# Hybrid decoder block: normalising and tap sums on GpSimd, tap scaling on ScalarE

## What was changed

VectorE's addition of the sink, its four multiplications of the probabilities by the reciprocals, and its two tap operations per channel block are taken out. GpSimd adds the sink, multiplies the four heads' probabilities by the reciprocals in one operation, and adds two scaled taps. ScalarE writes these taps, each scaled by its weight, into two new buffers. GpSimd now walks `conv_order` too and issues the weight loads between this work.

```diff
--- before.py
+++ after.py
@@ -176,12 +176,15 @@
         za = Alloc(base["Z"], Z)
         qrot = za.get(BF16, [8, MW])
         assert za.cur <= base["Z"] + 3 * D * 4
+        tap1 = za.get(F32, [MW])
+        assert za.cur <= base["Z"] + 3 * D * 4
         za.cur = base["Z"] + 3 * D * 4
         cs = [za.get(F32, [512]) for _ in range(2)]
         chbuf = [za.get(F32, [T + 4]) for _ in range(2)]
         cacc = [za.get(F32, [MW]) for _ in range(2)]
         prob = [za.get(BF16, [512]) for _ in range(3)]
         pdp = [za.get(BF16, [2, 512]) for _ in range(2)]
+        tap0 = za.get(F32, [MW])
         ga = Alloc(base["G"], G)
         ln_g = ga.get(F32, [D])
         ln_b = ga.get(F32, [D])
@@ -236,6 +239,8 @@
         conv_step = signal("conv_step")
         attn_step = signal("attn_step")
         expd = signal("expd")
+        sink_in = signal("sink_in")
+        prob_ready = signal("prob_ready")
         ln_step = signal("ln_step")
         sd_ready = signal("sd_ready")
         normed = signal("normed")
@@ -424,7 +429,7 @@
                 p, i = STEPS[u][s]
                 nq = queries(i)[1]
                 b = begin((u, "PT", s), PTB)
-                pe.wait_ge(attn_step.s, attn_step.at((u, s, "prob")))
+                pe.wait_ge(prob_ready.s, prob_ready.at((u, s)))
                 pT = ps[:, b, :].bitcast(BF16)
                 for g in range(4):
                     ins = pe.transpose(pT[:, g * nq:(g + 1) * nq], prob[s % 3][0:nq, g * 128:(g + 1) * 128], ident[0:nq, 0:nq])
@@ -571,13 +576,14 @@
                 nq = queries(i)[1]
                 sl = s % 2
                 bs = [banks.of((u, "S", s, kv))[0] for kv in range(2)]
-                act.wait_ge(attn_step.s, attn_step.at((u, s, "sc")))
+                act.wait_ge(attn_step.s, attn_step.at((u, s, "negc")))
                 for g in range(4):
                     b, cj = bs[g // 2], g % 2
                     ins = act.activation(out=prob[s % 3][0:nq, g * 128:(g + 1) * 128], in_=ps[0:nq, b, cj * 128:(cj + 1) * 128],
                                          func=AF.Exp, bias=anegc[sl][0:nq, g:g + 1], scale=0.125, accum_out=arsum[sl][0:nq, g:g + 1])
                     if cj == 1:
                         ins.then_inc(free[b], 1)
+                act.wait_ge(sink_in.s, sink_in.at((u, s)))
                 act.activation(out=aesc[sl][0:nq, :], in_=asc[sl][0:nq, :], func=AF.Exp).then_inc(expd.s, expd.up((u, s)))
 
             def attn_out(u, s):
@@ -671,7 +677,13 @@
                             taken(act, (u, "B", a - 2, len(BT[u]) - 1))
                         c0 = 2 if u else 0
                         act.activation(out=cacc[a % 2][:, c0:MW], in_=chbuf[a % 2][:, c0 + 2:MW + 2], func=AF.Copy,
-                                       scale=scw[:, 3 * a + 2:3 * a + 3]).then_inc(tapped.s, tapped.up((u, a)))
+                                       scale=scw[:, 3 * a + 2:3 * a + 3])
+                        if a:
+                            act.wait_ge(conv_step.s, conv_step.at((u, a - 1, 0)))
+                        act.activation(out=tap1[:, c0:MW], in_=chbuf[a % 2][:, c0 + 1:MW + 1], func=AF.Copy,
+                                       scale=scw[:, 3 * a + 1:3 * a + 2]).then_inc(tapped.s, tapped.up((u, a, 1)))
+                        act.activation(out=tap0[:, c0:MW], in_=chbuf[a % 2][:, c0:MW], func=AF.Copy,
+                                       scale=scw[:, 3 * a:3 * a + 1]).then_inc(tapped.s, tapped.up((u, a, 0)))
                 if u == 0:
                     act.activation(out=kc_, in_=krot[:, (NB + 1) * 128:(NB + 2) * 128], func=AF.Copy)
                     act.activation(out=vc, in_=v[:, NB + 1, :], func=AF.Copy).then_inc(kept.s, kept.up("kv"))
@@ -740,9 +752,6 @@
                 dve.wait_ge(attn_step.s, attn_step.at((u, s, "max")))
                 dve.scalar_tensor_tensor(out=anegc[sl][0:nq, :], in0=amx[sl][0:nq, :], scalar=-0.125, in1=nsink[0:nq, 4 * p:4 * p + 4],
                                          op0=ALU.mult, op1=ALU.min).then_inc(attn_step.s, attn_step.up((u, s, "negc")))
-                dve.wait_ge(attn_step.s, attn_step.at((u, s, "negc")))
-                dve.tensor_tensor(out=asc[sl][0:nq, :], in0=sinkp[0:nq, 4 * p:4 * p + 4], in1=anegc[sl][0:nq, :], op=ALU.add).then_inc(
-                    attn_step.s, attn_step.up((u, s, "sc")))
 
             def probabilities(u, s):
                 p, i = STEPS[u][s]
@@ -753,11 +762,6 @@
                     attn_step.s, attn_step.up((u, s, "den")))
                 dve.wait_ge(attn_step.s, attn_step.at((u, s, "den")))
                 dve.reciprocal(out=arden[sl][0:nq, :], in_=aden[sl][0:nq, :]).then_inc(attn_step.s, attn_step.up((u, s, "rden")))
-                dve.wait_ge(attn_step.s, attn_step.at((u, s, "rden")))
-                for g in range(4):
-                    pg = prob[s % 3][0:nq, g * 128:(g + 1) * 128]
-                    ins = dve.tensor_scalar(out=pg, in0=pg, scalar1=arden[sl][0:nq, g:g + 1], scalar2=None, op0=ALU.mult)
-                ins.then_inc(attn_step.s, attn_step.up((u, s, "prob")))
 
             def split(u, s):
                 p, i = STEPS[u][s]
@@ -832,16 +836,6 @@
                         b = landed(dve, (u, "H", a, t))
                         dve.tensor_tensor(out=cb[:, t0 - 252:t0 - 252 + n], in0=ps[:, b, 0:n], in1=cs[k % 2][:, 0:n], op=ALU.mult).then_inc(
                             free[b], 1)
-                        if t == len(CT[u]) - 1:
-                            c0 = 2 if u else 0
-                            dve.wait_ge(tapped.s, tapped.at((u, a)))
-                            dve.scalar_tensor_tensor(out=ca[:, c0:MW], in0=cb[:, c0 + 1:MW + 1], scalar=scw[:, 3 * a + 1:3 * a + 2],
-                                                     in1=ca[:, c0:MW], op0=ALU.mult, op1=ALU.add).then_inc(
-                                conv_step.s, conv_step.up((u, a, 1)))
-                            dve.wait_ge(conv_step.s, conv_step.at((u, a, 1)))
-                            dve.scalar_tensor_tensor(out=ca[:, c0:MW], in0=cb[:, c0:MW], scalar=scw[:, 3 * a:3 * a + 1],
-                                                     in1=ca[:, c0:MW], op0=ALU.mult, op1=ALU.add).then_inc(
-                                conv_step.s, conv_step.up((u, a, 0)))
                     elif kind == "B":
                         t0, n = BT[u][t]
                         if t == 0:
@@ -958,6 +952,32 @@
                 taken(pool, key)
                 pool.tensor_tensor(out=dst, in0=rt0[k % 2][:, 0:n], in1=swp[k % 2][:, 0:n], op=ALU.add).then_inc(rot.s, rot.up(key))
 
+            def sink_shift(u, s):
+                p, i = STEPS[u][s]
+                nq = queries(i)[1]
+                feed((u, "S", s, 1))
+                pool.wait_ge(attn_step.s, attn_step.at((u, s, "negc")))
+                pool.tensor_tensor(out=asc[s % 2][0:nq, :], in0=sinkp[0:nq, 4 * p:4 * p + 4], in1=anegc[s % 2][0:nq, :], op=ALU.add).then_inc(
+                    sink_in.s, sink_in.up((u, s)))
+
+            def normalise(u, s):
+                p, i = STEPS[u][s]
+                nq = queries(i)[1]
+                pool.wait_ge(attn_step.s, attn_step.at((u, s, "rden")))
+                ps_ = prob[s % 3][0:nq, :].rearrange("p (a b) -> p a b", a=4)
+                pool.tensor_tensor(out=ps_, in0=ps_, in1=arden[s % 2][0:nq, :].unsqueeze(2).broadcast_to([nq, 4, 128]),
+                                   op=ALU.mult).then_inc(prob_ready.s, prob_ready.up((u, s)))
+
+            def taps(u, a):
+                c0 = 2 if u else 0
+                feed((u, "H", a, len(CT[u]) - 1))
+                for k, tap in ((1, tap1), (0, tap0)):
+                    pool.wait_ge(tapped.s, tapped.at((u, a, k)))
+                    if k == 0:
+                        pool.wait_ge(conv_step.s, conv_step.at((u, a, 1)))
+                    pool.tensor_tensor(out=cacc[a % 2][:, c0:MW], in0=cacc[a % 2][:, c0:MW], in1=tap[:, c0:MW], op=ALU.add).then_inc(
+                        conv_step.s, conv_step.up((u, a, k)))
+
             def shift(u, key, r, group):
                 nr = 2 if r == HALO else 128
                 feed(group)
@@ -984,6 +1004,17 @@
                     elif kind == "q":
                         t0, n = QT[u][t]
                         rope_sum(u, ("q", j, t), qrot[:, j, t0 - 254:t0 - 254 + n], n)
+                if u == 0:
+                    pool.wait_ge(const_in[3].s, 16)
+                ns = len(STEPS[u])
+                for kind, a, t in conv_order(u):
+                    if kind == "slot":
+                        if a < ns:
+                            sink_shift(u, a)
+                        if 0 <= a - 1 < ns:
+                            normalise(u, a - 1)
+                    elif kind == "H" and t == len(CT[u]) - 1:
+                        taps(u, a)
                 for i in range(2):
                     pool.wait_ge(lnp_in[i].s, lnp_in[i].at((u, 1)))
                 for kind, n, r in out_order(u):
```

## The program it belongs to

```python
def reference(x, w_in, attn_sinks, short_conv_w, w_out, ln1_g, ln1_b, ffn_w_up, ffn_conv_w, ffn_w_down, ln2_g, ln2_b):
    # x (2, 8192, 2048) f32; split points 1024 | 128 | 128 | 1024 | 1024 | 1024
    proj = x @ w_in
    q, k, v, gate_b, gate_c, h = split(proj)
    q, k = rope(q), rope(k)                                    # 16 query heads, 2 key/value heads of 64
    attn = sliding_window_gqa(q, k, v, attn_sinks)             # window 128; the softmax has one sink per head
    conv = gate_b * causal_depthwise_conv(gate_c * h, short_conv_w)     # 3 taps
    x = layer_norm(alpha * x + concatenate([attn, conv]) @ w_out, ln1_g, ln1_b)
    a, g = split(causal_depthwise_conv(x @ ffn_w_up, ffn_conv_w))
    x = layer_norm(alpha * x + (silu(a) * g) @ ffn_w_down, ln2_g, ln2_b)
```

## Baseline

| | |
|---|---|
| median of 3 runs | 2903.16 us (2897.17 to 3002.02) |
| profiled execution: its own time, its span | 2905.09 us, 2903.6 us |
| TensorE busy | 2701.7 us, 93% |
| VectorE busy | 1554.0 us, 54% |
| ScalarE busy | 735.0 us, 25% |
| GpSimd busy | 426.7 us, 15% |
| share of TensorE in the chain of work that ended last | 78% |

### Profiler output for the unedited kernel

One profiled execution on the slowest core, in us unless ns is written; L12 is line 12 of the kernel. 1 busy time (PEld: TensorE's weight loads), 2 busy tenths in 40 slices (PEclk: granted clock), 3 DMA queues, 4 the chain that ended last, 5 costly groups with the idle time before them and its releaser, 6 DMA issues.

```text
span 2903.6 us, 55270 instructions; the slowest of 8 cores (2887.5 to 2903.6 us)
## 1 busy us (share of the span) xinstructions
PE 2701.7 (93%) x20688; PEld 1929.9 (66%) x20688; DVE 1554.0 (54%) x2738; ACT 735.0 (25%) x1719; POOL 426.7 (15%) x444
## 2 busy tenths in 40 slices
PE   4988997999999999999879999989999999999993
PEld 3655586667767867866744445866786686686683
DVE  1476646454455355355664765546535535544566
ACT  2633303521121022022135331152202202202212
POOL 3300004300110010010262000241001001001005
PEclk8999999999999999999989999999999999999997
DMA  9633270643543543543776325444354344344332
GB/s 145 128 49 59 45 160 16 126 74 61 96 75 60 95 73 57 97 74 60 127 189 124 59 45 107 105 94 86 62 89 80 62 85 84 64 80 87 65 61 116
DMA packets 81557, 248.23 MB, mean 85 GB/s; under 512 B 7442, under 2 KB 36242, under 8 KB 76178
## 3 DMA queue, kind: packets, MB, share of 16 engines
q0 software_dynamic: 60048, 199.95, 41.5%
q1 hardware_dynamic: 21252, 44.74, 4.7%
HBM read 427.81 MB, written 16.78 MB: 153 GB/s over the span
## 4 chain that ended last, share of the span: by engine, by line
PE 78%; DVE 7%; issue 5%; ACT 5%; DMA 3%; POOL 1%; DVEq 0%; POOLq 0%; another core or an unknown queue 0%; ACTq 0%
PE ps L405 52%; PE ps L551 16%; PE ps L519 5%; PE ps L541 2%; ACT arena L595 2%; DMA arena<-x 1%; DVE arena L789 1%; ACT arena L577 1%; DMA arena<-w_in 1%; DVE arena L739 1%; DVE arena L838 1%; DVE ps L737 1%; ACT arena L566 1%; DVE arena L783 1%; ACT arena L673 1%
## 5 line engine op out<-in xcount | busy, mean ns | idle before, releaser
L405 PE MATMUL ps<-arena 128*128 128x342 bf16 (+4 forms) x11232 | 1727.4, 315 | 53.4 <-DMA arena<-x 37.1
L405 PEld LDWEIGHTS ps<-arena 128*128 128x128 bf16 x11232 | 1084.4, 98 | 674.3 <-issue 79.1
L551 PE MATMUL ps<-arena 128*128 128x256 bf16 x4928 | 550.6, 275 | 32.7 <-DVE arena L914 24.9
L551 PEld LDWEIGHTS ps<-arena 128*128 128x128 bf16 x4928 | 485.2, 99 | 97.9 <-issue 38.0
L624 ACT ACTIVATE arena<-ps 128x342 f32<-128x342 f32 x528 | 237.9, 453 | 1209.1 <-PE ps L405 1209.0
L889 DVE TENSOR_SCALAR arena<-arena 128x1024 f32<-128x1024 f32 x176 | 132.0, 750 | 545.0 <-ACT arena L624 544.3
L914 DVE TENSOR_TENSOR arena<-arena,ps 128x256 f32<-128x256 f32 x384 | 157.4, 417 | 200.9 <-PE ps L551 186.4
L519 PE MATMUL ps<-arena 128*128 128x256 bf16 (+1 forms) x2176 | 246.3, 276 | 4.1 <-DVE arena L850 2.2
L945 POOL DMA_DIRECT2D arena<-w_up x176 | 116.0, 661 | 905.1 <-PE ps L405 669.8
L519 PEld LDWEIGHTS ps<-arena 128*128 128x128 bf16 (+1 forms) x2176 | 212.6, 98 | 35.7 <-issue 7.3
L895 DVE SCALAR_TENSOR_TENSOR arena<-arena 128x1024 f32<-128x1024 f32 x176 | 226.0, 1284 | 18.8 <-DVE arena L892 0.5
(11 more groups left out here) (73 smaller groups left out, 1247.8 us busy)
## 6 DMA issues: line engine op xcount, KB each, us to landing
arena<-w_up POOLq DMA_DIRECT2D x176, 512.0 KB, 6.8
arena<-w_down POOLq DMA_DIRECT2D x64, 704.0 KB, 7.2
arena<-w_in POOLq DMA_DIRECT2D x68, 512.0 KB, 6.6
arena<-xtm SPq DMA_DIRECT2D x16, 1024.0 KB, 22.3
arena<-w_out POOLq DMA_DIRECT2D x16, 1024.0 KB, 10.7
out<-arena SPq DMA_DIRECT2D x16, 1024.0 KB, 4.1
arena<-ln SPq DMA_DIRECT2D x8, 1024.0 KB, 10.1
arena<-x POOLq DMA_DIRECT2D x8, 512.0 KB, 19.3
```

What stands on the lines that cost most here:

```text
L405: ins = pe.matmul(ps[:, b, 0:n], w[:, kc, :], src[:, kc, t0:t0 + n], start=(kc == 0), stop=(kc == KC - 1))
L551: ins = pe.matmul(ps[:, b, 0:NW], hT[cq][:, r * 128:(r + 1) * 128], w[:, cq, :], start=(cq == 0), stop=(cq == CQ - 1))
```

## A guess before measuring

The prediction took TensorE's 41.1 us of waits at the scores as all the change can win directly. 41 goes, about 20 to 25 returns through GpSimd, roughly 16 us gained: 2887 us, range 2862 to 2920.

## On the chip

Change in run time: -0.31%.

| | before | after |
|---|---|---|
| median of 9 runs each | 2902.09 us | 2893.29 us |
| ratio of after to before, 95% interval | | 0.9969 (0.9958 to 0.9979) |
| profiled execution: its own time, its span | 2905.09, 2903.6 us | 2891.74, 2890.2 us |
| VectorE, ScalarE, GpSimd busy | 1554.0, 735.0, 426.7 us | 1467.6, 768.9, 580.9 us |
| convolution and attention stage, first unit (mean of 8 cores) | 247.1 us | 236.7 us |

A stage is counted here from the first matmul of the scores to the first of the output projection. The kernel became 9 us faster, and the stages explain it: the first became 10.4 us shorter and the second 0.2 us longer, while the time between the two stages stayed the same (1190.6 and 1190.4 us, means of the cores).

The account below looks back on a forecast made before the run.

Parts of the forecast that it names:

- TensorE's 41.1 us of waits at the scores: Convolution and attention stages: TensorE stands still 24.9 + 16.2 = 41.1 us until ScalarE's exponentials empty the score banks.
- Most of the 41 us was to go: At the scores: merges, up to 3.7 us late behind VectorE's taps, go ahead at once, so most of 41 us goes.
- GpSimd was to give back 20 to 25 us: At the transposes: GpSimd's normalising ends some 9 us after a channel's last H, so about 20 to 25 us returns.
- an addition in the rotary stage: GpSimd's addition of 512 columns, 1261 ns, from which normalising was put at about 1.25 us and a tap addition at 2.5.
- 1.3 us for each of 16 channels: Transposes' wait for GpSimd, up to 4 us, averaged over slot positions: about 1.3 us per channel, some 20 us.
- Roughly 16 us were to be gained: Whole kernel: 41 us goes and about 20 to 25 returns, roughly 16 us gained.
- Both terms of the sum: The 41 us that goes at the scores, and the about 20 to 25 us that returns through GpSimd.
- The kernel was to end slower if GpSimd collides with VectorE: VectorE's 512 columns over two SBUF operands at 1110 ns, and 4 us at every channel, would make 2930 us.

## Afterwards

### Why the prediction was right, and what its sum had wrong

Main cause. All of this is in the two stages in which the convolution and the attention steps run between one another. VectorE's two tap operations per channel no longer stand ahead of its work on the next scores, and TensorE's waits at the scores for ScalarE fell from 42.1 to 12.8 us (core 1): with the taps alone moved they were 19.4 us, with the normalising and the sink addition alone 34.3 us. Nearly all of that came back as a new wait: GpSimd did the normalising only behind a channel's two tap sums, 4.1 to 4.9 us together, and TensorE's transposes waited 27.1 us for it. Placing these sums behind the next slot's normalising, with no work changed, took the new wait to zero and the kernel to 2851 to 2853 us, against 2893.29 us for the change and about 2902 us before. Cutting the sums in quarters, which made a channel's two 1.1 us longer together, raised the wait to 41.5 us and the time to 2905 to 2910 us.

- The prediction took TensorE's 41.1 us of waits at the scores as all that the change can win directly. The waits were the right thing to count, but not the limit. In the kernel with the sums behind the normalising, 31.0 us of waits were gone on core 1 and its two stages were 47.1 us shorter. TensorE's busy time for the same matmuls fell by 16.0 us, while its granted clock rose from 0.94 and 0.97 of full speed to 0.98 and 1.00. So a microsecond of waiting went with about one and a half of time in these stages; behind one wait of 4.08 us the granted clock was at 0.50, and 16 matmuls took 5.36 us instead of 3.63.
- Most of the 41 us was to go: right, 42.1 to 12.8 us on core 1. The prediction then put the whole 41 into its sum; what went was 29.3.
- GpSimd was to give back 20 to 25 us, because the normalising stands behind the tap sums: right in its cause and nearly in its size, 27.1 us. It took its lengths from an addition in the rotary stage, by which a sum of 1026 columns would take 2.5 us and the normalising 1.25; they took 2.18 and 1.04 us. Shorter operations and yet a longer wait: the prediction had 1.3 us for each of 16 channels, and the trace has 15 waits of 1.8 us on average, up to 3.3.
- Roughly 16 us were to be gained: the measured gain is 9 us (2902.09 to 2893.29 us), and 11.4 us in the two stages of core 1. Both terms of the sum erred towards too large a gain, 29 for 41 and 27 for 20 to 25, and alone they leave only about 2 us. The other 9 are in no term: the transposes' waits of 3.9 us for VectorE vanished, and the same matmuls took 5.2 us less. The mechanism was right, a gain at the scores mostly lost again behind the tap sums; that the forecast came within 7 us is in part luck, since errors towards a larger gain and gains that it left out partly cancelled.
- The kernel was to end slower if GpSimd collides with VectorE. The prediction read the size of such a collision from a mean, 1110 ns for 512 columns over two SBUF operands in the rotary stage. The trace of the kernel before has 16 of these 18 operations at 0.68 us, and two, beside GpSimd's additions of 2048 columns, at 4.18 and 4.90 us: not a slower operation but a full stop. It does collide in the changed stages too, where VectorE's operation over 4 columns took up to 1.85 instead of 0.16 us. In the full change that is hidden behind GpSimd's own queue: in each of 15 waits the reciprocals were ready 1.8 to 5.4 us before GpSimd was, and cutting the sums in quarters took the stop down to 0.75 us and made TensorE wait no less. With the taps alone moved it is the cost that shows: the kernel took 2904.06 us, no less than before (ratio 1.0009), with 28.3 us of waits for a normalising that had never left VectorE; with the sums held back until it was done, 2859.15 us.

What stays open: why the first unit's stage gained 10.4 us and the second's nothing. The waits say that it is so (29.9 to 23.0 us on core 1 in the first, 17.2 to 17.9 in the second), and the positions of the slots between the groups differ, but no run changed them alone. Open too is what the 16 to 19 us of waits at the scores that are left in the two fastest kernels come from.

### What to carry to other kernels

When work moves to an idle engine that executes in order, ask what will stand behind it there: a long operation that nobody needs soon goes behind the short one that the busiest engine waits for. Moving the sums behind the next step's normalising was worth 40 us here, more than four times what the move itself brought. The same holds for an engine that shares SBUF access with the idle one: a long GpSimd operation also stops VectorE's small ones, so its place matters even when nothing else on GpSimd is urgent: with the taps alone moved it was 2904 us with the sums ahead of VectorE's normalising and 2859 us with them behind it.

### What the runs showed of the hardware

- VectorE's operations over two SBUF operands stood still until a running GpSimd addition over SBUF had ended: up to 2.30 us for 4 columns that take 0.16 us, with the taps alone moved, and 4.18 and 4.90 us for 512 columns that take 0.68 us, in the kernel before. Multiplying bf16 probabilities in place by a scalar took up to 2.41 us for 128 columns that take 0.25 us, with the taps alone moved, and at most 0.36 us with the sums held back.
- GpSimd added 1026 f32 columns in 1.99 to 2.36 us, 2.18 on average, and 256 in 0.68 us, so four pieces cost 2.7 us: cutting is not free. It multiplied 512 bf16 columns by four broadcast scalars in 1.04 us.
- TensorE's granted clock went with its waits: the second unit's stage ran at 0.97 with 17.2 us of waits in 223, the longest 4.1, and at 1.00 with 4.6 us of waits in 204, the longest 1.2. Within the stage it is one level or the other: behind a wait of 4.08 us it was 0.50 (1.2 GHz) from 1631.0 to 1635.5 us, and 1.00 (2.4 GHz) from 1637 us on.
